# Diffusion trunk layer, fp32: experts' w1 and w3 as the stationary operand, and the projection's modulation sum one tile later with one transfer for the queries

### Which function is being tuned?

```python
mod = silu_c @ ada_w[i] + ada_b[i]                       # 1024 x 6144
u = x * (1 + sc1) + sh1;  z = u @ w_qkv                  # 2048 x 1024 @ 1024 x 1536
y = windowed_sink_gqa(...)                               # 16 heads of 64, 4 KV heads
x = layer_norm(DEEPNORM_ALPHA * x + g1 * y, ...)
# expert_choice_ffn on x * (1 + sc2) + sh2:
aff = softmax(t @ router);  gate, idx = top_k(aff^T, 256)
xg = t[idx]                                              # 16 experts x 256 x 1024
hid = silu(xg @ w1) * (xg @ w3)                          # w1, w3: 16 x 1024 x 2048
y = (hid @ w2) * gate                                    # w2: 16 x 2048 x 1024
x = layer_norm(DEEPNORM_ALPHA * x + g2 * scatter_add(y, idx), ...)
```

### Which lines change?

In the experts, w1 and w3 become stationary: a sub is now all eight row blocks of 256 columns of the weight, and the tokens move, their high and low parts side by side in `xt` (512 columns for the high part of the weight, 256 for its low part). `hid` comes out turned, so `turn_hid` goes. The right half of each PSUM bank (high weight times low tokens) has to be added to the left half: ScalarE moves it to SBUF and VectorE adds. In the projection the modulation's sum is taken one step later, its bias has two buffers, and the queries are stored by one transfer with another layout. Semaphores in `choice` are merged, and the load of the sink comes after the first load of queries and keys.

```diff
@@ projection @@
-        qt_out = early[:, 1, :].bitcast(F32R).rearrange("p (a r n) -> p a r n", a=2, n=P)
+        qt_out = early[:, 1, :].bitcast(F32R).rearrange("p (r h n) -> p r h n", h=2, n=P)
...
-                    for a in range(2):
-                        for side in range(2):
-                            rows = slice(side * d.DH, (side + 1) * d.DH)
-                            sp.dma_start(qt[rows, a ^ side], out_q[rows, a]).then_inc(q_stored, 16)
+                    sp.dma_start(scratch["qt"][bass.ds(lt, 1)].rearrange("t p (r h) n -> (t p) r h n", h=2),
+                                 qt_out.bitcast(F32)).then_inc(q_stored, 16)
+                    store_mod(lt)
...
             def step(s, b):
                 t = s - 1
-                if in_range(s - 2) and is_latent(s - 2):
-                    finish_mod(s - 2 - S0)
...
+                    if n == 1 and in_range(s - 2) and is_latent(s - 2):
+                        finish_mod(s - 2 - S0, b)
                     if n == 1 and in_range(t) and is_latent(t):
                         add_ada(t - S0)
...
-                if in_range(s - 1) and is_latent(s - 1):
-                    sum_ada(s - 1 - S0)
+                    if n == 0 and in_range(s - 2) and is_latent(s - 2):
+                        sum_ada(s - 2 - S0)
@@ ExpertWeights.convert @@
-        src = self.raw[r][:, (u % 2) * self.KH:(u % 2 + 1) * self.KH, :]
+        if u % self.SUBS < 4 * self.FC:
+            src = self.raw[r][:, :, (u % 2) * BANK // 2:(u % 2 + 1) * BANK // 2]
+        else:
+            src = self.raw[r][:, (u % 2) * self.KH:(u % 2 + 1) * self.KH, :]
@@ experts @@
+        FIRST = {4 * (q // 2) + q % 2 + 1: q for q in range(PAIRS)}
+        SECOND = {4 * (q // 2) + q % 2 + 3: q for q in range(PAIRS)}
+        LOWER = {4 * (q // 2) + q % 2 + 4: q for q in range(PAIRS)}
+        TURN_X = {4 * FC + 1 + f: f for f in range(FILLS)}
...
+        def done_before(e, n):
+            return FILLS + (PAIRS + FILLS) * e + n
... ScalarE, body, ahead of split_x and convert(act, e, u + RING, "hi")
+                    if u in FIRST:
+                        q = FIRST[u]
                         act.wait_ge(used, SUBS * e + u)
+                        wait(act, hid_done, PAIRS * e + q - 1)
+                        act.activation(act_out[q % 2][:], ps[(u - 1) % RING_PS][:, :, d.CAP:2 * d.CAP],
+                                       ACT.Copy).then_inc(right_moved, 1)
+                        act.wait_ge(added_up, 2 * PAIRS * e + u)
+                        act.activation(act_out[q % 2][:], act_out[q % 2][:], ACT.Silu).then_inc(activated, 1)
+                    if u in SECOND:
+                        q = SECOND[u]
+                        act.wait_ge(used, SUBS * e + u)
...
+                        act.activation(hid[q % 2][:], ps[(u - 1) % RING_PS][:, :, d.CAP:2 * d.CAP],
+                                       ACT.Copy).then_inc(right_moved, 1)
+                        act.wait_ge(hid_done, PAIRS * e + q + 1)
+                        act.activation(ht_hi[:, 2 * q:2 * q + 2, :], hid[q % 2][:], ACT.Copy).then_inc(hi_done, 1)
... VectorE, body, ahead of split_x and convert(dve, e, u + RING, "lo")
+                    if u in FIRST:
+                        q = FIRST[u]
+                        dve.wait_ge(right_moved, 2 * PAIRS * e + u)
+                        dve.tensor_tensor(act_out[q % 2][:], ps[(u - 1) % RING_PS][:, :, 0:d.CAP], act_out[q % 2][:],
+                                          ALU.add).then_inc(added_up, 1)
+                    if u in SECOND:
+                        q = SECOND[u]
+                        dve.wait_ge(right_moved, 2 * PAIRS * e + u)
+                        dve.tensor_tensor(hid[q % 2][:], ps[(u - 1) % RING_PS][:, :, 0:d.CAP], hid[q % 2][:],
+                                          ALU.add).then_inc(added_up, 1)
+                        dve.wait_ge(added_up, 2 * PAIRS * e + u)
+                        dve.wait_ge(activated, PAIRS * e + q + 1)
+                        dve.tensor_tensor(hid[q % 2][:], hid[q % 2][:], act_out[q % 2][:], ALU.mult).then_inc(hid_done, 1)
+                    if u in LOWER:
+                        q = LOWER[u]
+                        dve.wait_ge(hi_done, done_before(e, q + 1))
+                        dve.tensor_tensor(ht_lo[:, 2 * q:2 * q + 2, :], hid[q % 2][:],
+                                          ht_hi[:, 2 * q:2 * q + 2, :].bitcast(F32), ALU.subtract).then_inc(lo_done, 1)
... TensorE
+            def turn_x(e, f):
+                bank = bank_x(e, f)
+                pe.wait_ge(gathered, 16 * NS * (e + 2))
+                if not isinstance(e, int) or e >= 0:
+                    pe.wait_ge(lo_done, done_before(e, PAIRS + f))
...
-            def turn_hid(e, c):
-                pe.wait_ge(hid_done, FC * e + c + 1)
-                for f in fills_hid(c):
-                    turn(e, f, lambda s, k: hid[:, s, (2 * (f % 2) + k) * P:(2 * (f % 2) + k + 1) * P])
...
+                        if u == 0:
+                            wait(pe, added_up, 2 * PAIRS * e)
+                        elif u < RING_PS:
+                            wait(pe, y_done, 2 * NS * (e - 1) + NS * u)
+                        else:
+                            pe.wait_ge(added_up, 2 * PAIRS * e + u - RING_PS + 1)
+                        for f in range(2):
+                            cols = slice(f * P, (f + 1) * P)
+                            for k in range(d.KD):
...
+                                pe.matmul(acc[:, f, :], hi[:, k, cols], xt[:, k].rearrange("p a n -> p (a n)"),
+                                          start=(k == 0), stop=False)
+                                last = pe.matmul(acc[:, f, 0:d.CAP], lo[:, k, cols], xt[:, k, 0, :],
+                                                 start=False, stop=(k == d.KD - 1))
```

More of the change, by code:

```diff
@@ L155, in projection @@
         ada_sum = sb("ada_sum", [P, MC])
-        mod_bias = sb("mod_bias", [1, MC])
+        mod_bias = [sb(f"mod_bias{b}", [1, MC]) for b in range(2)]
         mod_out = sb("mod_out", [1, MC])
@@ L290, in _ @@
             sp.wait_ge(pads_stored, 64)
-            sp.wait_ge(q_stored, 64 * d.NT)
-            for s in (k_stored, v_stored, mod_stored):
+            for s in (q_stored, k_stored, v_stored, mod_stored):
                 sp.wait_ge(s, 16 * d.NT)
@@ L327, in split_hi @@
                 if n < NBLK - 1:
-                    wait(act, q_stored, 64 * (t - S0))
-                    act.activation(qt_out[:, 0, FILL * n:FILL * (n + 1), :], bank[:], ACT.Copy,
-                                   scale=d.DH ** -0.5).then_inc(hi_done, 1)
+                    wait(act, q_stored, 16 * (t - S0))
+                    for odd in range(2):
+                        rows = slice(odd * d.DH, (odd + 1) * d.DH)
+                        last = act.activation(qt_out[rows, FILL * n:FILL * (n + 1), odd, :], bank[rows], ACT.Copy,
+                                              scale=d.DH ** -0.5)
+                    last.then_inc(hi_done, 1)
                 else:
@@ L408, in split_lo @@
                     pairs = slice(FILL * n, FILL * (n + 1))
[L409 to L412, removed]
+                    for odd in range(2):
+                        of, to = (slice(x * d.DH, (x + 1) * d.DH) for x in (odd, 1 - odd))
+                        last = dve.scalar_tensor_tensor(out=qt_out[to, pairs, odd, :], in0=bank[of], scalar=d.DH ** -0.5,
+                                                        in1=qt_out[of, pairs, odd, :].bitcast(F32),
                                                         op0=ALU.mult, op1=ALU.subtract)
@@ L460, in add_ada, with finish_mod @@
                                              in1=ada_sum[:], op0=ALU.mult, op1=ALU.add).then_inc(ada_added, 1)
-            def finish_mod(n):
+            def finish_mod(n, b):
                 dve.wait_ge(mod_summed, n + 1)
                 wait(dve, mod_stored, 16 * n)
-                dve.tensor_tensor(mod_out[:], ps_m[0:1, 0:MC], mod_bias[:], ALU.add).then_inc(mod_ready, 1)
+                dve.tensor_tensor(mod_out[:], ps_m[0:1, 0:MC], mod_bias[b][:], ALU.add).then_inc(mod_ready, 1)
             def step(s, b):
                 t = s - 1
-                if in_range(s - 2) and is_latent(s - 2):
-                    finish_mod(s - 2 - S0)
                 for n in range(NBLK):
@@ L772, in _ @@
             load_qk(0, 0)
+            sp.dma_start(sink[:], io["attn_sink"].broadcast_to([P, d.H])).then_inc(sink_loaded, 16)
             load_qk(0, 1)
@@ L1358, in __init__ @@
         self.raw = [sb(f"raw{b}", [P, 2 * self.KH, BANK]) for b in range(self.RAW)]
-        self.w_hi = [sb(f"w_hi{b}", [P, self.KH, BANK], F32R) for b in range(self.RING)]
-        self.w_lo = [sb(f"w_lo{b}", [P, self.KH, BANK], F32R) for b in range(self.RING)]
+        self.w_hi = [sb(f"w_hi{b}", [P, self.KH * BANK], F32R) for b in range(self.RING)]
+        self.w_lo = [sb(f"w_lo{b}", [P, self.KH * BANK], F32R) for b in range(self.RING)]
```

(132 more changed lines are left out.)

79 lines of the change are left out of this document (33 added, 46 removed).

### What did one profiled run look like?

The page is one execution under the profiler, slowest core; times in us unless marked ns, Lnnn a source line. Parts: engine busy times, 40 slices in busy tenths (PEclk is TensorE's granted clock), DMA queues, the critical chain, the costliest instruction groups (busy, mean ns, idle before and its releaser), DMA issues.

```text
span 3498.6 us, 48076 instructions
## 1 busy us (share of the span) xinstructions
PE 3319.5 (95%) x16936; PEld 2696.4 (77%) x16936; DVE 2054.1 (59%) x2412; ACT 1539.3 (44%) x1979; POOL 756.2 (22%) x653
## 2 busy tenths in 40 slices
PE   7999679999999769999999999999999999999996
PEld 4777557777777558888888888888888888888885
DVE  3666557777777655555555555555555555555766
ACT  3222166666666424334434444343344344443442
POOL 0111145555555400000000000000000000000656
PEclk9999889999999879999999999999999999999998
DMA  7555643333333345665655656656656556566773
GB/s 246 145 156 156 175 138 103 113 108 113 107 105 114 122 148 177 213 204 183 214 186 199 215 177 206 212 176 211 203 183 213 187 198 215 178 206 222 253 271 132
DMA packets 376808, 619.60 MB, mean 177 GB/s; under 512 B 19074, under 2 KB 147106, under 8 KB 376738
## 3 DMA queue, kind: packets, MB, share of 16 engines
q1 hardware_dynamic: 362500, 577.54, 49.4%
q0 software_dynamic: 10080, 36.97, 4.5%
q10 hardware_dynamic: 4160, 4.19, 0.4%
HBM read 544.59 MB, written 74.07 MB: 177 GB/s over the span
## 4 chain that ended last, share of the span: by engine, by line
PE 57%; DVE 2%; issue 2%; ACT 1%; POOL 1%; DMA 0%; POOLq 0%; ACTq 0%; DVEq 0%
PE ps_b L2012 28%; PE ps_a L2012 26%; PE ps_et L1953 2%; ACT w_hi L1380 1%; DVE w_lo L1383 1%; DVE hid L1893 1%; POOL rstd L1709 0%; PE ps_i L1943 0%; DVE stats L1840 0%; DMA xg<-tok_scr,index 0%; POOL tile L1715 0%; DMA spare<-res_scr,index_near 0%; POOL tile L1713 0%; POOL spare L1713 0%; POOL spare L1715 0%
## 5 line engine op out<-in xcount | busy, mean ns | idle before, releaser
L1383 DVE TENSOR_TENSOR w_lo<-raw,w_hi 128x2048 fp32r<-128x2048 f32 x384 | 899.1, 2342 | 955.8 <-ACT w_hi L1380 955.8
L1380 ACT ACTIVATE w_hi<-raw 128x2048 fp32r<-128x2048 f32 x384 | 735.8, 1916 | 1259.0 <-PE ps_a L2012 669.0
L1781 POOL DMA_INDIRECT res_scr<-y,index_out x30 | 68.1, 2272 | 1590.0 <-DVE y L1834 1471.7
L2012 PE MATMUL ps_b<-w_hi,xt_hi 128*128 128x512 f32 x1024 | 402.7, 393 | 0.0
L2012 PE MATMUL ps_a<-w_hi,xt_hi 128*128 128x512 f32 x1024 | 400.7, 391 | 0.0
L2012 PE MATMUL ps_b<-w_hi,xt_lo 128*128 128x512 f32 x1024 | 399.3, 390 | 0.0
L2012 PE MATMUL ps_b<-w_lo,xt_hi 128*128 128x512 f32 x1024 | 399.2, 390 | 0.0
L2012 PE MATMUL ps_a<-w_hi,xt_lo 128*128 128x512 f32 x1024 | 399.0, 390 | 0.0
L2012 PE MATMUL ps_a<-w_lo,xt_hi 128*128 128x512 f32 x1024 | 398.7, 389 | 0.0
L1083 DVE TENSOR_TENSOR pt_lo<-ps_pt,pt_hi 128x512 fp32r<-128x512 f32 x320 | 217.7, 685 | 113.1 <-ACT pt_hi L937 111.0
L930 ACT ACTIVATE prob<-ps_s,neg_max 128x641 f32<-128x641 f32 x256 | 202.9, 794 | 89.6 <-DVE neg_max L1069 88.9
(11 more groups left out here) (265 smaller groups left out, 6149.4 us busy)
## 6 DMA issues: line engine op xcount, KB each, us to landing
raw<-in_moe_w SPq DMA_DIRECT2D x192, 2048.0 KB, 7.9
k_in<-kt_scr SPq DMA_DIRECT2D x64, 384.0 KB, 4.0
first_ring<-in_ada_w SPq DMA_DIRECT2D x22, 1024.0 KB, 11.9
qt_scr<-first_ring SPq DMA_DIRECT2D x64, 256.0 KB, 4.0
q_in<-qt_scr SPq DMA_DIRECT2D x64, 256.0 KB, 3.5
v_in<-v_scr SPq DMA_DIRECT2D x64, 192.0 KB, 3.2
kt_scr<-late SPq DMA_DIRECT2D x16, 512.0 KB, 3.8
xa_in<-in_x SPq DMA_DIRECT2D x16, 512.0 KB, 4.0
```

Source lines behind the costliest of these rows:

```text
L1380: eng.activation(self.w_hi[b][:], src, ACT.Copy).then_inc(self.w_hi_done, 1)
L1383: eng.tensor_tensor(self.w_lo[b][:], src, self.w_hi[b][:].bitcast(F32), ALU.subtract).then_inc(self.w_lo_done, 1)
L1781: pool.indirect_dma_start(scratch["res"], bass.IndirectOffsetOnAxis(ap=index_out[s][:], axis=0), y[:, s, :], None, compute_op=ALU.add).the ...
L2012: last = pe.matmul(acc[:, s, :], x[:, k0 + k, rows], w[b][:, k, :], start=(first and k == 0 and i == 0), stop=(stop and k == KH - 1 and i ...
```

### What were the times without the change?

| | before |
|---|---|
| median of 3 runs (lowest to highest) | 3499.47 us (3499.14 to 3500.39) |
| the profiled execution | 3500.47 us, span 3498.6 us |
| mean granted TensorE clock | 0.978 |
| TensorE matmul busy | 3319.5 us, 95% |
| VectorE busy | 2054.1 us, 59% |
| ScalarE busy | 1539.3 us, 44% |
| stretch 1531 to 2000 us: PE, DVE, ACT busy | 468.45, 254.05, 188.85 us of 469 |
| stretch 30 to 420 us: PE, DVE, ACT busy | 346.53, 232.56, 114.40 us of 390 |

### Faster or slower?

Change in run time: +5.6%.

The kernel got slower: 3695.62 us (median of 4 runs, 3693.68 to 3697.47) against 3499.93 us in the same comparison, a ratio of 1.0558 (95% interval 1.0539 to 1.0576). The forecast was slower by 130 us; it is 196 us.

A forecast was written before the change was run, and what follows sets the result against it. TensorE was taken to bound the experts, with a serial ScalarE and VectorE loop adding pauses. 180 + 15 - 72 - 22 + a few was put at about +130, so 3630 us, range 3530 to 3690.

The forecast's parts named there:

- The loop takes 5.45 and 6.15 us per sub: Experts, subs 1 to 16: a ScalarE and VectorE turn takes about 5.45 us, or 6.15 with multiply and high part of hid.
- About 12 us of pause in each of 15 experts, 5 from the list's order and 7 of backlog: Before sub 17, TensorE waits for the last LOWER: about 5 us even without backlog, plus 7 of backlog; 180 us in all.
- 4.4 for the one-hot table: Experts, sub 1: the one-hot table's 4.4 us enter the ScalarE and VectorE loop and add to its backlog.
- the slack of 3 us: Experts, before sub 17: some 3 us of slack were taken off the loop's backlog, leaving 7 us.
- About 1 us per expert for a lower clock after the pause: Experts, pause before sub 17: the clock falls there, costing perhaps 15 us more over 15 experts.
- The sub of w1 and w3 stays at 5.45 us: Experts, w1 and w3: columns per sub are kept (16 of 512, 16 of 256), so a sub stays at 5.45 us.
- 72 us in the sum: Experts: removing 512 transposes of hid and the waits on it gains 67.9 + 7.6 us, entered as -72.
- a few: The sum's last term: a few us added for short matmuls, with no exact size.
- The pauses come in 15 experts and the rest is as before: Experts: 12 us of pause in each of 15, 180 us; no extra loss was named for the kernel's end.
- The projection gains 22 us: Projection: most of TensorE's 25.5 us of waiting for the modulation's sum goes, entered as -22.
- The way to the other side: Experts: engines overlap more, the last LOWER is early, only gains remain, about 3410 us; chance of faster 0.17.

### Why the change made the kernel slower, and what the prediction missed

The main cause is one wait of TensorE in each expert. An expert is 24 pieces of work, the subs; subs 0 to 15 are w1 and w3. The transposes of the next expert's tokens stood ahead of sub 17, and the first of them waited for the last LOWER (VectorE's operation that writes the low part of `hid`). In VectorE's list that LOWER stands behind the low weights of sub 19, which need sub 16 used. TensorE waited 171.0 us there, 11.4 in each of 15 experts. With the four transposes moved three subs later, and nothing else changed, the kernel fell from 3695.6 to 3512.9 us; that shows the cause for 183 of the 196 us. The wait has two parts. In subs 1 to 16 ScalarE and VectorE hand results to and fro (the loop: low weights, add, silu or multiply and high part, next high weights, next low weights). With only this loop opened, by putting ScalarE's high weights ahead of the silu, the wait was 5.2 us per expert, the part that the list's order makes, and the time 3564.9 us; the other 6.2 us are the loop's backlog. With the transposes moved and the loop opened the kernel took 3465.6 us.

Point by point:

- *The loop takes 5.45 and 6.15 us per sub.* Right: the trace after has 5.39 and 6.22 us. This came from durations before and from reading both engines' lists in order.
- *About 12 us of pause in each of 15 experts, 5 from the list's order and 7 of backlog.* The place, the path and the 5 are right, and the sum is near: 11.4 us. That the backlog came out at 6.2 is luck, as two of its terms failed and cancel. The forecast was 4.4 for the one-hot table (one VectorE operation that stands in its list at sub 1), plus 16 x 0.35 as each sub of 5.45 us falls behind the loop, less 3 of slack. High weights for sub 4 can be written when sub 1 has been used, and those for sub 19 when sub 16 has. Here are the last matmuls of subs 1 and 16 and those two writes (start, duration):

```profile
2000.32 0.28 PE L2025 MATMUL ps_e<-xt,w_lo 128*128 128x256 f32 x1
...
2004.84 1.90 ACT L1379 ACTIVATE w_hi<-raw 128x2048 fp32r<-128x2048 f32 x1
...
2085.73 0.39 PE L2041 MATMUL ps_e<-w_hi,ht_lo 128*128 128x512 f32 x1
...
2092.30 1.89 ACT L1379 ACTIVATE w_hi<-raw 128x2048 fp32r<-128x2048 f32 x1
```

  The first write was 4.2 us late, so the slack of 3 us, for which no row was given, was next to nothing. In the fifteen turns that follow the lag grew by only 1.9 us, to 6.2, and not by 5.6, as TensorE's own subs were longer than 5.45 us.
- *About 1 us per expert for a lower clock after the pause.* Too small. After the pause the granted clock was 0.50, the level of 1.2 GHz, for some 4 us (0.50 from 2097 to 2100 us and 0.72 on average from 2100 to 2103). Sub 17 began at 2097.94 and ended at about 2105.23 us, 7.3 us where 5.45 is usual: 1.9 us in this expert, and by that an estimated 28 in all. The Trainium skill, page "TensorE: Matmul & The Clock Gate", section "What's actually happening", says that the array's clock is gated by how busy it has been lately and that the levels are half and full. The trace agrees in both levels, 0.50 after the pause and 1.00 ahead of it.
- *The sub of w1 and w3 stays at 5.45 us, since the columns are the same.* This step failed. It took 5.66 us without any wait, 0.21 us more, in 256 subs 54 us. With the transposes moved and the loop opened an expert took 137.4 us, with the experts of before 137.5, so the gain of the removed transposes and of the waits on `hid` (72 us in the sum, about 55 by these times: the 54 and 16 x 0.1) is gone. The sum had only "a few" us for this. It was stated as +130, while its terms with a size make 101; the 29 between them have no source. In the changed kernel the end of the pause is set by the loop and not by TensorE, so there quicker subs would have made the pause longer instead; this follows from the lists and was not tried.
- *The pauses come in 15 experts and the rest is as before.* This step failed too. From expert 14's sub 4 to the end, the kernel after took 330.0 us against 280.3, 50 us more, where the sum had 4 (12 of pause and 1 of clock less 4.5 of gain, 8.5, for an expert with a pause, and the gain of 4.5 for the last). There the last layer norm's tiles go through the same lists. With the transposes later but the loop closed it still took 320.2 us; with the loop opened as well, 281.9. So 38 us are the loop with the tiles' work in it. Its turns were longer there: four of them took 29.74 us, 7.4 each instead of 5.8.

```profile
3425.02 2.29 DVE L1382 TENSOR_TENSOR w_lo<-raw,w_hi 128x2048 fp32r<-128x2048 f32 x1 [2.57 <-ACT w_hi L1379]
...
3454.76 2.29 DVE L1382 TENSOR_TENSOR w_lo<-raw,w_hi 128x2048 fp32r<-128x2048 f32 x1 [2.56 <-ACT w_hi L1379]
```

- *The projection gains 22 us.* It gained more: 36 by the start of the experts, of which 33 are there when attention's first scores start (396.72 instead of 429.99 us). TensorE's 25.5 us of waiting for the modulation's sum are 0.2 us. The other 8 to 11 us were not taken apart; the transfer of the queries, the sink's load and the merged semaphores were never tried apart.

The sum again. 14 experts gave +180 where 8.5 x 14 = 119 was forecast, the end +50 where 4 was, and the projection -36 where -22 was. The forecast of +101 by its terms, plus 61, plus 46, less 14, plus 2 for the start of the experts, makes 196, the measured difference of spans. The 61 us are 4.4 in each of 14 experts. As an account of TensorE's own time they are 3.4 for the slower subs, 1.0 for the smaller gain and 0.9 for the clock, less 0.6 for the shorter pause, which is right to within 0.3.

The way to the other side that the prediction named (the two engines overlap, the last LOWER is early, only the gains remain, 3410 us) did not come in the changed kernel. Where two further edits made it so, the time was 3465.6 us, as the gain in the experts was not there.

### What carries over to other kernels?

When an engine's list is reordered, follow each new wait back through the *list* of the engine it waits for: an operation that is ready early is late if it stands behind one that is not, and moving the consumer by three places gave back 183 us here. If two engines hand a small result to and fro in every step, add the whole round trip, not the busy shares: ScalarE at 46% and VectorE at 61% made a loop of 5.8 us a turn, longer than TensorE's 5.66 us. Equal columns do not mean equal time on TensorE; count matmuls as well, and repeat the sum for the first and last rounds of a loop, where other work enters the same lists.

### What did the runs show of the hardware?

- A matmul of 512 columns started every 0.227 us after another of its kind; in turn with one of 256 columns the pair took 0.354 us, and in groups of eight 0.350 us (2.80 / 8). A short one in a group took 0.120 us. By the formula of the Trainium skill, page "TensorE: Matmul & The Clock Gate", section "Back-to-back issue gap", for an isolated matmul at the full clock the estimate is 0.216 us for 512 columns and 0.109 for 256, and the same section gives about 0.131 us for 512 columns in a sustained stream. These streams took 0.011 us more than the formula for each length and came nowhere near 0.131, and the runs decide.
- VectorE operations with both inputs in SBUF were held up by GpSimd's on SBUF. In expert 14 of the kernel after, a multiply of 0.69 us took 2.19 and a LOWER of 0.68 us took 2.90, each ending 0.54 us after a GpSimd operation (3400.34 after 3396.34 + 3.46 = 3399.80, and 3403.16 after 3399.87 + 2.75 = 3402.62), while an add from PSUM beside them took its usual 0.68:

```profile
3396.34 3.46 POOL L1726 TENSOR_TENSOR spare<-spare,row_g 128x1024 f32<-128x1024 f32 x1 [3.63 <-ACT spare L1830]
3397.44 0.68 DVE L1918 TENSOR_TENSOR hid<-ps_e,hid 128x512 f32<-128x512 f32 x1
3398.15 2.19 DVE L1922 TENSOR_TENSOR hid<-hid,act_out 128x512 f32<-128x512 f32 x1
3399.87 2.75 POOL L1728 TENSOR_TENSOR spare<-spare,row_b 128x1024 f32<-128x1024 f32 x1
3400.26 2.90 DVE L1926 TENSOR_TENSOR ht_lo<-hid,ht_hi 128x512 fp32r<-128x512 f32 x1
```

  The Trainium skill, page "SBUF — State Buffer", section "SBUF: two separate sides", says that the two engines share one pair of ports, locked for a whole instruction, and that a VectorE operation with two SBUF inputs takes part in it against a GpSimd operation that reads SBUF; the trace agrees. What this cost in the last experts was not measured apart. It is not the loss at the end by itself: with the transposes moved and the loop opened a multiply took 2.19 us and a LOWER 2.92 us there too (at 3212.03 and 3214.14 us), and the end took 281.9 us.
